# Prefix tiles of a hybrid decoder block: convolution taps read from PSUM, input gate as a sigmoid, its product and two squared chunks on GpSimd

### What is the reference?

```python
def reference(x, ...):                     # x [4, 4096, 1024] float32
    h = rmsnorm(x, norm1_g)
    xa, ga, q, k, v, gr, sa, sb = split(h @ w_in)      # 512,512,512,512,512,512,1024,1024
    xa = causal_depthwise_conv(xa, conv_w, conv_b)     # 4 taps over time, per channel
    r = sigmoid(blockdiag(xa, w_r) + b_r)
    i = sigmoid(blockdiag(xa, w_i) + b_i)
    log_a = -8 * r * softplus(-lam)
    u = sqrt(-expm1(2 * log_a)) * (i * xa)
    h_t = exp(log_a_t) * h_(t-1) + u_t                 # scan over time
    ya = gelu(ga) * h
    yb = silu(gr) * head_rmsnorm(retention(rope(q), rope(k), v))   # 8 heads, state over time
    m = sigmoid(sa) * (ya @ w_branch_a) + sigmoid(sb) * (yb @ w_branch_b)
    x = x + m @ w_out
    x = x + relu(rmsnorm(x, norm2_g) @ w_ff1) ** 2 @ w_ff2
    return rmsnorm(x, norm_f_g)
```

### What was edited?

In prefix tiles the three remaining convolution taps read `xa` in its PSUM bank in place of a copy in SBUF. ScalarE copies only the last three columns to a small `halo` tile, from which VectorE adds the edge columns (`edges`). The input gate is computed as a sigmoid with the factor of the square root adapted. Its product with the convolved `xa` moves from VectorE to GpSimd, as do the squares of chunks 3 and 6 of the next tile, which were ScalarE's. GpSimd takes the product `gated_in` of the tile before and the bfloat16 cast channel block by channel block, in turn. The core of the diff (constants, memsets and renamed waits are left out):

```diff
@@ -31,6 +31,8 @@
 PREFIX_CASTS = (0, 2, 3, 3)
 
 FIRST = (0, 3, 4, 2, 1)
+
+POOL_SQUARES = (3, 6)
 
 
 class Queue:
...
@@ -282,6 +284,9 @@
 
     spare = [H[1][:, 2 * i:2 * i + 2, :].rearrange("p a t -> p (a t)").bitcast(F32) for i in range(4)]
     xa_ext = [sb(f"xa_ext{j}", [128, T + 3]) for j in range(4)]
+    halo = sb("halo", [128, 2, 4, 5])
+    edge_p = sb("edge_p", [128, 4, 3, 3])
+    edge = sb("edge", [128, 4, 3])
     rl = [sb(f"rl{i}", [128, T]) for i in range(2)]
     gg = [sb(f"gg{i}", [128, T]) for i in range(2)] + [sgr[0], sgr[1]]
     L4b = [sb(f"L4_{i}", [128, T]) for i in range(2)]
...
@@ -386,11 +392,14 @@
             norm_no.setdefault((kind, st), len(norm_no))
 
     single_no = {}
+    pool_no = {}
     added_no = {}
     sum_no = {}
     for nm, st, i in stat_no:
         part = pieces(nm, st)[i]
-        if len(part) == 1:
+        if nm == "n1" and 1 <= st <= NST and i in POOL_SQUARES:
+            pool_no[nm, st, i] = len(pool_no)
+        elif len(part) == 1:
             single_no[nm, st, i] = len(single_no)
         else:
             for c in part:
...
@@ -401,6 +410,8 @@
     def squared(nm, st, i):
 
         u = (nm, st, i)
+        if u in pool_no:
+            return "p_sx", pool_no[u] + 1
         return ("a_sq", single_no[u] + 1) if u in single_no else ("p_sq", sum_no[nm, st, pieces(nm, st)[i][-1]] + 1)
 
     def pair_place(nm, st):
...
@@ -497,7 +508,7 @@
         if nm == "gr":
             return "d_gr", c + 1
         if nm == "xa":
-            return "a_xa" if st > NST else "a_tap", n + 1
+            return ("d_cv", conv_done(n)) if st < NST else ("a_tap" if st == NST else "a_xa", n + 1)
         if nm == "ga":
             return "a_gg", c + 1
         if m == 0 and (nm == "sa" or nm == "sb" and i < 3):
...
@@ -579,7 +590,17 @@
 
     def conv_done(n):
 
-        return 3 * (n + 1) if n < 4 * NST + 4 else 12 * NST + 12 + 4 * (n - 4 * NST - 3)
+        three = min(n + 1, 4) + min(max(n + 1 - 4 * NST, 0), 4)
+        return 3 * three + 4 * (n + 1 - three)
+
+    def shifted_halo(par):
+
+        h = halo[:, par]
+        return bass.AP(h.tensor, h.offset, [h.ap[0], (5, 4), (1, 3), (1, 3)])
+
+    def gated_done(n):
+
+        return ("p_u", n + 1) if n < 4 * NST else ("d_u", n + 1 - 4 * NST)
 
     def h1(st):
         return H[st % 2] if st < NST else H[0]
...
@@ -618,6 +639,8 @@
                 if st >= 2:
 
                     q.wait_ge(*squared("n1", st - 2, 7))
+                    if st >= 3 and POOL_SQUARES:
+                        q.wait_ge(*squared("n1", st - 2, POOL_SQUARES[-1]))
                     q.wait_ge("d_h", 8 * h_no["n1", st - 2] + 8)
                 sync.dma_start(out=xbuf[b][:, 0:4 * T], in_=x_d[st][:, 0:4 * T]).then_inc(sems[f"l_xa{b}"], 16)
                 sync.dma_start(out=xbuf[b][:, 4 * T:8 * T],
...
@@ -1034,17 +1060,23 @@
             def xa(st, j):
                 n = 4 * st + j
                 q.wait_ge("pe_xa", n + 1)
-                if st > 0:
-
+                if st > NST:
                     q.wait_ge("d_cv", conv_done(n - 4))
-                    q.wait_ge("p_h", n - 3)
+                    q.wait_ge("p_h", n - 3 - 4 * NST)
                 if st == NST + 1:
                     q.wait_ge("a_sb", 8)
-                a.copy(out=xa_ext[j][:, 3:T + 3], in_=psum(("xa", st, j))).then_inc(sems["a_xa"], 1)
+                if st >= NST:
+                    a.copy(out=xa_ext[j][:, 3:T + 3], in_=psum(("xa", st, j))).then_inc(sems["a_xa"], 1)
+                else:
+
+                    if st >= 2:
+                        q.wait_ge("d_eg", 2 * (st - 1))
+                    last3 = xa_ext[j][:, 0:3] if st == NST - 1 else halo[:, st % 2, j, 0:3]
+                    a.copy(out=last3, in_=psum(("xa", st, j))[:, T - 3:T]).then_inc(sems["a_xa"], 1)
                 if st <= NST:
 
                     if st > 0:
-                        q.wait_ge("d_u", n - 3)
+                        q.wait_ge(*gated_done(n - 4))
                         q.wait_ge("p_xcb", n - 3)
                     elif j == 0:
                         q.wait_ge("l_ca", 16)
...
@@ -1058,7 +1090,10 @@
 
             def gates(st, j):
                 n, m = 4 * st + j, st - NST
-                tables(EXP, GELU)
+                if st < NST:
+                    tables(SIGM)
+                else:
+                    tables(EXP, GELU)
                 q.wait_ge("pe_gtr", n + 1)
                 if n == 0:
                     q.wait_ge("d_par", 4)
...
@@ -1084,8 +1119,12 @@
                     q.wait_ge("p_ya", 4 * m + j - 1)
                 else:
                     q.wait_ge("pe_o", 4 * m)
-                a.activation(out=lru3(st, j), in_=GY, func=AF.Tanh, bias=hbi[:, j:j + 1],
-                             scale=0.5).then_inc(sems["a_ti"], 1)
+                if st < NST:
+                    a.activation(out=lru3(st, j), in_=GY, func=AF.Sigmoid, bias=bi[:, j:j + 1],
+                                 scale=1.0).then_inc(sems["a_ti"], 1)
+                else:
+                    a.activation(out=lru3(st, j), in_=GY, func=AF.Tanh, bias=hbi[:, j:j + 1],
+                                 scale=0.5).then_inc(sems["a_ti"], 1)
 
             def decays(st, j):
                 n = 4 * st + j
...
@@ -1106,7 +1145,8 @@
                 L2 = lru2(st, j)
                 q.wait_ge("a_a2", n + 1)
                 tables(SQRT)
-                a.activation(out=L2, in_=L2, func=AF.Sqrt, bias=sixt, scale=-1.0 / 16.0).then_inc(sems["a_mu"], 1)
+                a.activation(out=L2, in_=L2, func=AF.Sqrt, bias=fourth if st < NST else sixt,
+                             scale=-1.0 / 4.0 if st < NST else -1.0 / 16.0).then_inc(sems["a_mu"], 1)
 
             def gelu(st, j):
                 m = st - NST
...
@@ -1466,10 +1506,22 @@
             def conv(st, j):
                 n, xc = 4 * st + j, lru(xc4, xc2, st, j)
                 q.wait_ge("a_xa", n + 1)
-                if st > 0:
-                    q.wait_ge("p_h", n - 3)
-                else:
-                    q.wait_ge("d_zero", 4)
+                if st < NST:
+                    q.wait_ge("a_tap", n + 1)
+                    P = psum(("xa", st, j))
+                    for i, k in enumerate((2, 1, 0)):
+                        if i:
+                            q.wait_ge("d_cv", conv_done(n - 1) + i)
+                        v.scalar_tensor_tensor(out=xc[:, 3 - k:T], in0=P[:, 0:T - 3 + k], scalar=convw[:, j, k:k + 1],
+                                               in1=xc[:, 3 - k:T], op0=ALU.mult, op1=ALU.add).then_inc(sems["d_cv"], 1)
+                    if st > 0:
+                        q.wait_ge("d_cv", conv_done(n - 1) + 3)
+                        q.wait_ge("d_eg", 2 * st)
+                        v.tensor_tensor(out=xc[:, 0:3], in0=xc[:, 0:3], in1=edge[:, j, :],
+                                        op=ALU.add).then_inc(sems["d_cv"], 1)
+                    return
+                if st > NST:
+                    q.wait_ge("p_h", n - 3 - 4 * NST)
                 if st <= NST:
                     q.wait_ge("a_tap", n + 1)
                     v.scalar_tensor_tensor(out=xc, in0=xa_ext[j][:, 0:T], scalar=convw[:, j, 0:1], in1=xc,
...
@@ -1485,6 +1537,17 @@
                     v.scalar_tensor_tensor(out=xc, in0=xa_ext[j][:, k:k + T], scalar=convw[:, j, k:k + 1], in1=xc,
                                            op0=ALU.mult, op1=ALU.add).then_inc(sems["d_cv"], 1)
 
+            def edges(st):
+
+                q.wait_ge("a_xa", 4 * st)
+                q.wait_ge("d_zero", 1)
+                q.wait_ge("l_ca", 16)
+                v.tensor_tensor(out=edge_p, in0=shifted_halo((st - 1) % 2),
+                                in1=convw[:, :, 0:3].unsqueeze(2).broadcast_to([128, 4, 3, 3]),
+                                op=ALU.mult).then_inc(sems["d_eg"], 1)
+                q.wait_ge("d_eg", 2 * st - 1)
+                v.tensor_reduce(out=edge, in_=edge_p, op=ALU.add, axis=AX.X).then_inc(sems["d_eg"], 1)
+
             def gated(st, j):
                 L3 = lru3(st, j)
                 q.wait_ge("a_ti", 4 * st + j + 1)
...
@@ -1645,13 +1708,13 @@
                                            op1=ALU.mult).then_inc(sems["d_xf"], 1)
 
             def prefix(st):
+                if st > 0:
+                    edges(st)
                 for j in range(4):
                     conv(st, j)
                 if st == 0:
                     for t in range(4):
                         rope("k", 0, t)
-                    for j in range(4):
-                        gated(0, j)
                     for t in range(4):
                         value_decayed(0, t)
                     for c in range(8):
...
@@ -1668,8 +1731,6 @@
                     value_decayed(st, 2)
                     for c in range(8):
                         apply_h("n1", st + 1, c)
-                    for j in range(4):
-                        gated(st, j)
                     rope("k", st, 3)
                     value_decayed(st, 3)
 
...
```

(55 more changed lines are left out.)

### What did one profiled run look like?

How to read it: one execution, slowest core, us unless ns; L and a number is a source line. 1 busy time by engine, 2 the same in 40 slices (tenths; PEclk the granted TensorE clock), 3 DMA queues, 4 the chain that set the end, 5 groups by cost and what they waited for, 6 DMA issues and landing times.

```text
span 1085.4 us, 16740 instructions; the slowest of 8 cores (1078.7 to 1085.4 us)
## 1 busy us (share of the span) xinstructions
PE 1014.8 (93%) x5308; PEld 480.5 (44%) x5308; DVE 515.9 (48%) x775; ACT 499.5 (46%) x807; POOL 466.2 (43%) x479
## 2 busy tenths in 40 slices
PE   4898897879999999999999999999999999999997
PEld 1343333334444445444444454444444444474456
DVE  2879997664655414236554143355651432440013
ACT  3888983484545534234455342344554333233211
POOL 1243245346439844215288532062686430426400
PEclk9999999899999999999999999999999999999999
DMA  8899989555969994476467845763777466569632
GB/s 180 240 232 187 196 146 129 105 185 117 193 141 159 164 220 116 175 261 175 101 143 146 181 112 174 249 193 111 154 148 165 117 173 214 118 116 160 164 105 78
DMA packets 25924, 174.78 MB, mean 161 GB/s; under 512 B 2896, under 2 KB 5072, under 8 KB 6992
## 3 DMA queue, kind: packets, MB, share of 16 engines
q0 software_dynamic: 8976, 73.93, 42.2%
q1 hardware_dynamic: 16000, 93.50, 26.2%
q10 hardware_dynamic: 864, 6.29, 1.4%
HBM read 229.28 MB, written 27.26 MB: 236 GB/s over the span
## 4 chain that ended last, share of the span: by engine, by line
PE 73%; DVE 7%; issue 6%; DMA 5%; ACT 5%; POOL 3%; DVEq 0%; ACTq 0%; POOLq 0%; SPq 0%
PE psF L903 19%; PE psF L890 16%; PE psP L726 11%; PE psP L748 8%; PE psF L849 3%; DMA sb_wring<-scr 3%; PE psF L726 3%; PE psX L841 3%; PE psY L841 2%; DVE sb_R L1506 2%; DMA sb_wring<-wblk 2%; ACT L957 1%; PE psS L716 1%; PE psP L882 1%; PE psF L882 1%
## 5 line engine op out<-in xcount | busy, mean ns | idle before, releaser
L890 PE MATMUL psF<-sb_h,sb_wring 128*128 128x512 bf16 x976 | 221.1, 379 | 2.5 <-ACT sb_rl L1226 2.2
L903 PE MATMUL psF<-sb_hid,sb_wring 128*128 128x512 bf16 x928 | 209.6, 379 | 0.0
L1965 POOL TENSOR_TENSOR sb_hid<-sb_rl 128x512 bf16<-128x512 f32 x128 | 137.5, 1078 | 128.3 <-ACT sb_rl L1226 125.5
L726 PE MATMUL psP<-sb_h,sb_wring 128*128 128x512 bf16 x608 | 151.7, 389 | 13.2 <-DVE sb_h L1456 8.9
L748 PE MATMUL psP<-sb_wring,sb_h 128*128 128x512 bf16 x592 | 143.2, 386 | 11.8 <-DMA sb_wring<-scr 7.0
L890 PEld LDWEIGHTS psF<-sb_h,sb_wring 128*128 128x128 bf16 x976 | 95.0, 98 | 118.9 <-issue 5.3
L1226 ACT ACTIVATE sb_rl<-psF 128x512 f32<-128x512 f32 x124 | 73.6, 596 | 140.8 <-PE psF L890 107.9
L903 PEld LDWEIGHTS psF<-sb_hid,sb_wring 128*128 128x128 bf16 x928 | 88.3, 98 | 98.6
L726 PEld LDWEIGHTS psP<-sb_h,sb_wring 128*128 128x128 bf16 x608 | 59.7, 99 | 93.9 <-issue 30.1
L1620 DVE TENSOR_TENSOR sb_x<-psF,sb_x 128x512 f32<-128x512 f32 x53 | 36.5, 689 | 133.2 <-PE psF L903 119.9
L748 PEld LDWEIGHTS psP<-sb_wring,sb_h 128*128 128x128 bf16 x592 | 57.6, 99 | 83.2 <-issue 18.8
(11 more groups left out here) (225 smaller groups left out, 1468.4 us busy)
## 6 DMA issues: line engine op xcount, KB each, us to landing
sb_wring<-scr SPq DMA_DIRECT2D x67, 1024.0 KB, 7.1
sb_wring<-wblk POOLq DMA_DIRECT2D x52, 1024.0 KB, 11.6
scr<-wblk POOLq DMA_DIRECT2D x13, 1024.0 KB, 18.0
sb_x<-xt SPq DMA_DIRECT2D x10, 1024.0 KB, 18.1
outT<-sb_x ACTq DMA_DIRECT2D x6, 1024.0 KB, 6.7
scr<-sb_wring SPq DMA_DIRECT2D x5, 1024.0 KB, 31.1
sb_x<-xt POOLq DMA_DIRECT2D x2, 1280.0 KB, 9.0
sb_x<-xt SPq DMA_DIRECT2D x4, 512.0 KB, 8.2
```

The costliest lines, as they stand in the source:

```text
L726: ins = pe.matmul(out, lhsT=w3[:, c, cols], rhs=h1(st)[:, c, :], start=(c == 0), stop=(c == 7))
L890: ins = pe.matmul(out, lhsT=w3[:, c, (u % 4) * 128:(u % 4 + 1) * 128], rhs=H[1][:, c, :], start=(c == 0), stop=(c == 7))
L903: ins = pe.matmul(out, lhsT=w3[:, f, :], rhs=hid[:, f, :], start=(f == 0), stop=(f == 31))
L1965: p.tensor_tensor(out=hid[:, u, :], in0=rl[u % 2], in1=rl[u % 2], op=ALU.mult).then_inc(sems["p_hid"], 1)
```

### What were the times without the change?

| | before |
|---|---|
| median of 3 runs | 1086.81 us (1085.48 to 1086.87) |
| time of the profiled execution | 1086.92 us |
| its span (slowest core; all cores 1078.7 to 1085.4) | 1085.4 us |
| mean granted TensorE clock of the cores | 0.982 to 0.989 |
| busy over the span: TensorE, VectorE, ScalarE, GpSimd | 93%, 48%, 46%, 43% |
| busy in 91 to 124 us (prefix tile 2): TensorE, VectorE, ScalarE, GpSimd | 28.4, 30.5, 27.4, 11.7 of 33 us |
| busy in 124 to 157 us (prefix tile 3) | 29.3, 30.3, 27.5, 10.3 of 33 us |
| DMA share of the same two stretches | 1.00, 0.97 |
| load of a weight block issued by SyncE at 160.77 us | lands 30.66 us later |

### Faster or slower?

Change in run time: +2.0%.

The changed kernel takes 1107.88 us (median of 4 runs, 1107.54 to 1108.34) where the kernel before takes 1086.84 us beside it: ratio 1.0196, 95% interval 1.0179 to 1.0214. It is 21 us slower. The profiled execution's span is 1106.0 us; the cores lie between 1101.3 and 1106.0 us, with a mean granted TensorE clock of 0.975 to 0.978 (0.982 to 0.989 before).

The account below looks back on a forecast made before the run. In prefix tiles no engine alone was to set the pace, but a chain across TensorE, ScalarE and VectorE; GpSimd's order costs. 1086.8 + 13 (three tiles) - 1 (first tile) - 4 (behind the prefix) = 1095 us, range 1088 to 1102.

Parts of the forecast that it names:

- GpSimd's order stalls TensorE at chunks 3 and 6: Prefix tiles: TensorE waits about 4.5 us for squared chunk 3 behind GpSimd's fourth cast, another 2 us for chunk 6.
- Some of the second stall hides under the scans: Prefix tiles: part of the 2 us wait for chunk 6 is hidden, leaving 4 to 5 us lost per tile.
- The gain of 1 us in the first tile: First prefix tile: about 1 us gained, since two squares leave ScalarE's chain.
- The give-back behind the prefix: Behind the prefix: 3 to 5 us of loss vanish at TensorE's 7.0 us weight-block wait if later demand meets a drained queue.
- taking the gate products off VectorE frees little: Prefix tiles: VectorE's 2.49 us of gate products run while ScalarE still makes decays, so removing them gains little.
- The strongest way to the other side: Prefix: faster PSUM convolutions ready chunk 3 almost in time, ScalarE relief saves 2 to 3 us per tile; about 1083 us; faster 0.08.

### Why the prediction had the sign right and the size wrong

The forecast was 1095 us, 1088 to 1102 us, 8 us slower; measured were 1107.88 us against 1086.84 us, 21 us slower.

**Main cause, as measured.** In the three prefix tiles that have a predecessor, TensorE stands still for two squared chunks of the next tile that GpSimd makes too late: 5.6 us for chunk 3, which GpSimd took up only behind its fourth cast, and 3.0 us for chunk 6, behind a gate product that waits for a gate. Behind each wait TensorE's granted clock is lower: 0.50 of full speed in the eight matmuls of v 0 behind the first and 0.69 in those of k 2 behind the second, where it is 1.00 in k 0 ahead of both (k 0 to k 3 and v 0 to v 3 are TensorE's blocks of eight matmuls for k and v in a tile). Norm to norm, a tile takes 44.5 us and not 32.9 us. With both squares given back to ScalarE the kernel took 1084.2 us (ratio to the kernel before 0.9996); with both left on GpSimd but placed behind its first cast and ahead of its first gate product it took 1085.23 us (ratio 1.0005). So it is the place in an in-order list that costs the time, not the amount of work on GpSimd.

**That GpSimd's order stalls TensorE at chunks 3 and 6** was forecast and is right, with the mechanism as described. The sizes were short: 4.5 us was said for chunk 3 and 5.6 us measured, 2 us for chunk 6 and 3.0 us measured. The first grew because the convolution with its edge column comes every 2.73 us a block, not 2.5 us, and the whole chain of four stands ahead of chunk 3, while TensorE asks 0.4 us sooner. The second grew because the square, alone 1.04 us long, took 1.98 us beside VectorE's scans.

**"Some of the second stall hides under the scans", 4 to 5 us a tile in all** is one step that failed: the two stalls as forecast add up to 6.5 us, and hiding was to take about 2 us off. Over the three tiles nothing came off. With chunk 6 alone back on ScalarE, the stretch from the end of v 1 to the end of v 2 got 4.0 to 4.2 us shorter (the wait and the slow matmuls behind it). The norm then came 4.3 us behind v 2 and not 2.5 us, since VectorE was busy until then, so 1.8 to 2.0 us had indeed lain under its work. But the wait for chunk 3 shrank as well, to 4.2 and 3.9 us in the second and third of the tiles, because their convolutions started 2 us sooner behind the norm. In sum a tile was 4.0 us shorter (40.5 us against 44.5 us) and the kernel took 1098.89 us.

**The clock was left out of the sum.** This is the step that failed by most: the forecast counted the waits alone and put the slow work behind them at nothing. Behind the 5.6 us wait, eight matmuls took 3.41 us at a granted clock of 0.50, the 1.2 GHz level, and the next eight 2.2 us; at a granted clock of 1.00, the 2.4 GHz level, eight take 1.73 us. The mean granted clock of a tile was 0.85, against 0.95 to 1.00 before. With the two waits filled by matmuls that nobody reads, and the squares as late as ever (23.18 us behind the norm in both), the tile took 40.2 us and the kernel 1096.07 us: 4.3 us a tile were the clock. The Trainium skill, "TensorE: Matmul & The Clock Gate", section "What's actually happening", describes a gate on the array's clock that passes half of the pulses when the engine has been less busy; this trace agrees, with its granted clock of 0.50 behind the wait and 3.41 us in place of 1.73 us. The rows of the kernel before already held this pattern: behind the 7.0 us wait for a weight block, eight matmuls are listed with 3.57 us in place of 1.89 us.

The tile adds up from the two traces, each from the norm on (before from 114.92 us, after from 93.52 us): TensorE reaches chunk 3 0.4 us sooner, stands 5.8 us, runs 2.7 us longer to the end of v 1, stands 2.8 us longer at chunk 6, runs 1.3 us longer to the end of v 2, and the norm follows 0.5 us closer. That is 11.7 us against the measured 11.6 us.

**The gain of 1 us in the first tile** did not come: the next norm is applied at 48.90 us, before at 48.99 us. ScalarE saves two squares there, but then waits 1.53 us for the input of tile 1 to land (at chunk 4) and 1.06 us for TensorE to free a slot; the chain there was not ScalarE's work.

**The give-back behind the prefix** was right in kind and too small: 3 to 5 us were said, 12.2 us measured between the norm of the first main tile and its first scores. The weight block was no longer waited for at all (7.0 us), the slow clock behind that wait went with it (1.7 us on the block of eight right behind it), and a wait of 2.1 us for VectorE's rotary products disappeared. The weight block landed 19.1 us after its load was issued, not 30.7 us, and with both squares on GpSimd but early, without the loss in the prefix, the wait was back at 6.5 us: it is the longer prefix that takes it away, as forecast. This hid more than a third of what the three tiles lost (34.7 us); the sum was saved from a larger error by this one.

**That taking the gate products off VectorE frees little** was right, and for one reason more than was given. With both squares on GpSimd but asked for early enough, the tile takes 33.1 to 34.3 us (before 32.7 to 33.2 us), and VectorE is busy 30.3 us of it (before 30.2 us). The 2.49 us of products left, but four convolutions grew by 0.2 us each, two edge operations came (0.4 us), and four scans grew from 5.4 us to 6.8 us.

**The strongest way to the other side** was that convolutions free of GpSimd's traffic run so much faster that chunk 3 is nearly in time. It did not happen: the three passes of a block take 2.46 us from PSUM where they took 2.62 us from SBUF, and with the edge operation a block comes every 2.73 us where it came every 2.53 us.

### What carries over to other kernels?

When work moves to an idle engine, ask at which point of that engine's in-order list it stands and what the instructions ahead of it wait for: two squares of 1.04 us a tile, on an engine busy 16.9 of 44.5 us, cost 21 us here and nothing when they stood a few instructions earlier. Price a new wait of TensorE with the slow matmuls behind it, taken from a row of the same kernel behind a wait of like length; here 4.3 us of slow matmuls came on top of 8.6 us of waiting in a tile. Before adding up a loss, look for a transfer or another engine behind the stage that TensorE already waits for, since that wait shrinks first.

### What did the runs show of the hardware that was not expected?

A scan of 128x512 in fp32 and a GpSimd product of two SBUF tiles slow each other down nearly to the sum of both. VectorE and GpSimd in tile 2 of the kernel with both squares on GpSimd behind its first cast and ahead of its first gate product:

```profile
107.84 2.45 DVE L1569 TENSOR_TENSOR_SCAN sb_R<-sb_L,sb_hstate,sb_R 128x512 f32<-128x512 f32 x2
110.21 4.38 DVE L1569 TENSOR_TENSOR_SCAN sb_gg<-sb_hid,sb_hstate,sb_gg 128x512 f32<-128x512 f32 x2
```

```profile
109.53 1.83 POOL L1948 TENSOR_TENSOR sb_hid<-sb_hid 128x512 f32<-128x512 f32 x1 [1.52 <-ACT sb_hid L1123]
111.69 1.82 POOL L1948 TENSOR_TENSOR sb_hid<-sb_hid 128x512 f32<-128x512 f32 x1 [0.33 <-ACT sb_hid L1123]
```

The first two scans take 1.25 us each (GpSimd is idle from 108.01 to 109.53 us, and its next product starts 0.7 us before the second of them ends); the other two run beside a product and take 2.2 us each, while the products take 1.8 us in place of 1.27 us. The Trainium skill, "SBUF — State Buffer", section "SBUF: two separate sides", says that a VectorE operation with two SBUF inputs and a GpSimd operation that reads SBUF take turns on one pair of ports, each holding it for its whole instruction; this trace agrees, with 2.2 us against 1.25 us. No run here took the gate products alone back to VectorE, so that they are what keeps that version from gaining is read from the traces and was not tried.

The clock fell behind waits of 3.0 us too, and not only behind the 5.6 us one: the gate matmuls and the eight of k 2 follow the second wait of the changed kernel at reduced pace (2.50 us from 130.88 to 133.38 for the eight, granted clock 0.69). In the kernel with filled waits the same eight took 1.72 us.
